# First modulation by quarters, biases summed in PSUM, another order of the x loads, and zero states left out

## The chip, the cores and the metric

One Trainium2 chip, eight cores, one launch. Every core runs the same program on its own 1536 tokens; no core waits for another. The metric is the device time of the slowest core in microseconds (us).

## What is computed

One step of a diffusion backbone with D = 1024 and a hidden width of 2816. A layer is: a SwiGLU block, a mixer (bidirectional retention and spatial gating), a second SwiGLU block. Each reads its input through an RMS norm that is scaled and shifted by rows computed from a conditioning vector:

```python
mod_ctx = (jax.nn.silu(c_ctx)[None, :] @ w_ada[l] + b_ada[l]).reshape(1, N_MOD, D_MODEL)
mod_lat = (jax.nn.silu(c) @ w_ada[l] + b_ada[l]).reshape(Bs, N_MOD, D_MODEL)
...
hh = _rms(x, g_norm[0]) * (1 + mo(1)) + mo(0)
x = x + 0.5 * mo(2) * _rms(_swiglu(hh, w_ffn1_in, w_ffn1_out), g_norm[1])
...
# retention, chunk by chunk, forward, and backward on the flipped sequence
o = (jnp.einsum('bhij,bhje->bhie', scores, vc)
     + jnp.einsum('bhid,bhde->bhie', qc * q_dec, S))
S = S * chunk_dec + jnp.einsum('bhjd,bhje->bhde', kc * k_dec, vc)
```

New requests (prompts of 256 tokens, two chunks each) start from S = 0 in both directions.

## The kernel before

The 1536 tokens of a core are 12 chunks of 128 tokens. Chunks 0 to 7 are one group (G=0: a latent image, or four prompts), chunks 8 to 11 are two prompts (G=1: 8 and 9, 10 and 11). Activations stand feature-major in hT (8 blocks of 128 features by 1536 tokens, bf16), and tiles of 512 tokens (t = 0, 1, 2) go through the products. L is the block: 0 the first SwiGLU, 1 the mixer, 2 the second SwiGLU.

The order of all work is written by hand in the function order: it calls on(name, ...) for each step, and each engine's program executes its own part of the steps in that order. So an engine never overtakes: an instruction that waits holds up all that is behind it on its engine. Banks of PSUM (eight of 128x512 f32) are given out in turn by banks.take.

Weights come as 1 MB blocks (512 KB in bf16), one DMA each, into twelve slots W0 to W11, in the order of first use. Pool issues them: twelve at the start, and later each one as soon as the slot's last reader is done, at the step where that is due; Pool also makes rstd = (mean square + eps) ** -0.5 of every chunk (two small instructions, L1245 and L1248), in order with the loads. SyncE issues x, the tables and the rows. Both DMA queues share the core's 16 DMA engines.

The prologue, up to the first product of the first SwiGLU:

- setup: tables, masks, and three rows (g_norm, bias of scale, bias of shift) broadcast over 128 partitions by f32 products with a row of ones (RG, RA, RB); RA becomes (1+bias)*g.
- ada0: eight ada blocks (r=1 scale in W0 to W3, r=0 shift in W4 to W7), each 8 products of 256 columns (L516), into PSUM; VectorE adds them into RA and RB (L981, L984, L989).
- sq(0,c): the square of chunk c on ScalarE (L804), then rstd on Pool. pre(0,c): VectorE makes t1 = x*rstd*RA (L1013) and xn = t1+RB (L1019). T(0,c): eight transposes on TensorE (L598) and one copy into hT on ScalarE (L813).
- ada(r): the modulation rows for the other users (both the group's and the context's), 32 small products of 32x256, which read the same blocks W0 to W7 and free the slots; VectorE adds biases and norms from quad (L1000, L1006), SyncE stores them (L1339) and loads them again as rows broadcast over partitions (L1325).
- hid(0,j,t): 16 products of 512 columns with W of w1 j, a silu on ScalarE (L834), a product on VectorE (L1052). The first is hid(0,0,0), the second group of tokens begins with hid(0,0,1).

In the mixer's retention, UB(c) and uf(c) make a chunk's contribution k^T v to the backward and forward state (four products of 256 columns); VectorE sums it with the decayed state (L1093, four instructions of 128x256, for chunks that begin a sequence with a factor of zero); ScalarE casts the state that enters the chunk to bf16 (L856 backward, L870 forward); o(c) sums three products per head into PSUM: scores by v, decayed q by the forward state, decayed q by the backward state.

Of the kernel before, what the change touches and what calls it, by code (L numbers as in the profile page):

```python
# [146 lines left out]
def order(on):  # L147
# [4 lines left out]
    on("ada0")  # L152
    on("pre", 0, 0)
    for c in range(4):
        on("pre", 0, c + 1)
        on("T", 0, c)
        if c < 2:
            on("ada", c)
        on("sq", 0, c + 4)
    for i, (j, t) in enumerate([(j, 0) for j in range(4)] + [(j, t) for j in range(8) for t in range(2) if j > 3 or t]):  # L160
        if i < 3:
            on("pre", 0, i + 5)
        elif 11 <= i < 15:
            on("pre", 0, i - 3)
        on("hid", 0, j, t)
        if i < 4:
            on("T", 0, i + 4)
        elif 12 <= i:
            on("T", 0, i - 4)
        if 7 <= i < 11:  # L170
            on("sq", 0, i + 1)
        if i == 11:
            on("ada", 2)
    for j in range(8):
        on("hid", 0, j, 2)
# [157 lines left out]
def build_program():  # L333
# [21 lines left out]
    with es:  # L355
# [49 lines left out]

        def v_(c):
# [70 lines left out]

        def before_b(c_):
# [30 lines left out]
        def pe_prog(pe):  # L509
# [37 lines left out]
            def setup():  # L547
# [5 lines left out]
                for nm, row in (("RG", RG), ("RA", RA), ("RB", RB)):  # L553
                    b, before = banks.take2((nm + "_ps",), (nm + "0",))
                    for half in range(2):
                        for w in m.need("pe", ("ld_mod0",), ("onesf",), *before):
                            pe.wait_ge(*w)
                        mm(ps[:, b + half, :], onesf, row[0:1, half * 512:(half + 1) * 512], True, True, *([(nm + "_ps",)] if half else []))
# [5 lines left out]
            def ada0():  # L564

                for r in (1, 0):
                    b, before = banks.take2(("mod_ps", r), ("mod_read", r))
                    for q in range(4):
                        nm = ("ada", r, q)
                        w = W(nm)  # L570
                        out = ps[:, b + q // 2, (q % 2) * 256:(q % 2) * 256 + 256]
                        for k in range(8):
                            for x in m.need("pe", *before, ("w", nm), ("cT128",)):
                                pe.wait_ge(*x)
# [997 lines left out]
```

## Time and profile before

| | |
|---|---|
| time of the runs | 1290.54 us median of 2 (1289.14 to 1291.94) |
| profiled execution | 1291.05 us; spans of the cores 1281.9 to 1289.5 us, the slowest (core 7) is the profiled one |
| granted TensorE clock, mean of the span | 0.977 |
| busy: PE, DVE, ACT, POOL | 94%, 44%, 29%, 17% |
| chain that ended last | PE 86%, DMA 5%, DVE 4%, ACT 2% |
| DMA share in slices 1 to 4 (of 40) | 8, 9, 9 and 1 tenths |
| PE busy in slices 1 to 4 | 5, 3, 9 and 9 tenths |

PE is TensorE (PEld its weight loads), DVE VectorE, ACT ScalarE, POOL GpSimd, SP SyncE; L with a number is a line of the kernel. A slice is 32.2 us. The clock is given as a share of 2.4 GHz; 0.50 is the 1.2 GHz level. SPq, POOLq and ACTq rows are DMA issues.

### The profile page before, as it was taken

To read this page: it belongs to the slowest core of one execution; us is meant where nothing else is said; L and a number is where in the kernel's file an instruction comes from. 1 tells how busy PE (TensorE), PEld (TensorE's weight loads), DVE (VectorE), ACT (ScalarE), POOL (GpSimd) and SP (SyncE) were. 2 spreads that over 40 slices of the span, in tenths; PEclk is the share of its full clock that TensorE was granted. 3 is DMA by queue.
4 is the path that set the end of the run, shared out by engine and by line. 5 is a ranking of instruction groups with operands and counts; after the bars stand their busy time and mean duration, and the time that the engine had idled before them with its cause. 6 is when DMAs were issued, how large, how long until landed. Compare 5 with 4: busy or idle time off the path is not lost.

```text
span 1289.5 us, 17684 instructions; the slowest of 8 cores (1281.9 to 1289.5 us)
## 1 busy us (share of the span) xinstructions
PE 1211.1 (94%) x6321; PEld 578.3 (45%) x6321; DVE 564.1 (44%) x865; ACT 378.6 (29%) x557; POOL 224.1 (17%) x395
## 2 busy tenths in 40 slices
PE   5399999999999889999999988998999999999997
PEld 2244444444444444554444434554444444444443
DVE  3544122221453786987533486466435221121232
ACT  3233111111221444883211253362123211111111
POOL 2310111110112212342000242222112010000000
PEclk9699999999999998999999999999999999999999
DMA  8991799999236955039453559769966373331332
GB/s 146 219 200 36 114 165 172 170 143 194 86 118 154 200 119 126 17 73 196 68 89 66 112 167 201 127 134 158 158 137 148 83 130 51 55 57 51 116 114 98
DMA packets 44987, 160.17 MB, mean 124 GB/s; under 512 B 5779, under 2 KB 5979, under 8 KB 44894
## 3 DMA queue, kind: packets, MB, share of 16 engines
q0 software_dynamic: 27312, 97.66, 46.4%
q1 hardware_dynamic: 15862, 55.10, 14.1%
q10 hardware_dynamic: 1728, 6.29, 1.3%
q8 instruction: 52, 0.85, 0.3%
q14 instruction: 33, 0.27, 0.1%
HBM read 231.44 MB, written 25.24 MB: 199 GB/s over the span
## 4 chain that ended last, share of the span: by engine, by line
PE 86%; DMA 5%; DVE 4%; ACT 2%; issue 2%; POOL 1%; ACTq 0%; DVEq 0%; SPq 0%; POOLq 0%
PE ps L516 84%; DMA sb_U<-x_in 2%; DMA sb_W<-w_all 2%; PE ps L598 1%; DVE sb_Sb L1093 1%; PE ps L672 0%; DVE sb_t L1013 0%; POOL sb_rst L1248 0%; ACT sb_Sfbf L870 0%; ACT sb_U L856 0%; PE ps L708 0%; POOL sb_rst L1245 0%; DVE sb_t L1038 0%; DVE sb_xn L1019 0%; POOL sb_W L1237 0%
## 5 line engine op out<-in xcount | busy, mean ns | idle before, releaser
L516 PE MATMUL ps<-sb_hT,sb_W 128*128 128x512 bf16 x2688 | 596.5, 381 | 5.5 <-ACT sb_hT L813 5.5
L516 PEld LDWEIGHTS ps<-sb_hT,sb_W 128*128 128x128 bf16 x2688 | 261.7, 98 | 316.0 <-issue 11.5
L516 PE MATMUL ps<-sb_W,sb_U 128*128 128x512 bf16 (+1 forms) x1312 | 285.4, 379 | 16.0 <-DMA sb_W<-w_all 15.0
L1052 DVE TENSOR_TENSOR sb_U<-sb_tmp,ps 128x512 bf16<-128x512 f32 x132 | 90.6, 687 | 318.4 <-PE ps L516 296.6
L516 PEld LDWEIGHTS ps<-sb_W,sb_U 128*128 128x128 bf16 x1312 | 129.6, 99 | 165.6 <-issue 18.4
L1237 POOL DMA_DIRECT2D sb_W<-w_all x186 | 100.6, 550 | 593.6 <-PE ps L516 570.7
L516 PE MATMUL ps<-sb_W,sb_hT 128*128 128x512 bf16 x768 | 179.2, 389 | 13.9 <-DVE sb_Sb L1093 5.1
L834 ACT ACTIVATE sb_tmp<-ps 128x512 f32<-128x512 f32 x132 | 78.8, 597 | 328.6 <-PE ps L516 320.7
L516 PEld LDWEIGHTS ps<-sb_W,sb_hT 128*128 128x128 bf16 x768 | 75.1, 100 | 103.6 <-issue 24.7
L1038 DVE SCALAR_TENSOR_TENSOR sb_t<-ps,sb_rst,sb_RG 128x1024 f32<-128x1024 f32 x35 | 44.9, 1284 | 146.9 <-POOL sb_rst L1248 146.1
L827 ACT ACTIVATE sb_junk<-ps 128x1024 bf16<-128x1024 f32 x35 | 35.8, 1024 | 197.1 <-PE ps L516 197.1
L516 PE MATMUL ps<-sb_U,sb_W 128*128 128x512 bf16 x384 | 86.8, 379 | 0.6 <-DVE sb_W L1180 0.6
L1245 POOL TENSOR_SCALAR sb_rst<-sb_ssq 128x1 f32<-128x1 f32 x72 | 21.8, 303 | 347.5 <-ACT sb_junk L827 208.9
L913 ACT ACTIVATE sb_tmp<-ps 128x512 f32<-128x512 f32 x48 | 28.6, 597 | 126.3 <-PE ps L516 126.0
L516 PEld LDWEIGHTS ps<-sb_U,sb_W 128*128 128x128 bf16 x384 | 37.5, 98 | 46.2 <-issue 1.1
L1248 POOL TENSOR_TENSOR sb_rst<-sb_rst,sb_cols 128x1 f32<-128x1 f32 x72 | 50.4, 699 | 10.7 <-POOL sb_rst L1245 0.2
L813 ACT ACTIVATE sb_hT<-ps 128x1024 bf16<-128x1024 bf16 x36 | 36.7, 1020 | 41.7 <-PE ps L598 41.5
L1204 DVE TENSOR_TENSOR sb_tmp<-sb_tmp,ps 128x512 f32<-128x512 f32 x24 | 16.5, 687 | 67.3 <-PE ps L516 67.3
L1041 DVE TENSOR_TENSOR sb_xb<-sb_xb,sb_t 128x1024 f32<-128x1024 f32 x35 | 42.9, 1226 | 6.4 <-DVE sb_t L1038 6.4
L516 PE MATMUL ps<-sb_U 128*128 128x256 bf16 (+1 forms) x240 | 37.2, 264 | 3.4 <-ACT sb_xb L900 1.2
L598 PE MATMUL ps<-sb_identB,sb_xn 128*128 128x128 bf16 x288 | 23.0, 225 | 15.2 <-DVE sb_xn L1019 15.2
L1019 DVE TENSOR_TENSOR sb_xn<-sb_t,sb_RB 128x1024 bf16<-128x1024 f32 x28 | 34.3, 1226 | 4.3 <-DVE sb_t L1013 2.7
(141 smaller groups left out, 754.1 us busy)
## 6 DMA issues: line engine op xcount, KB each, us to landing
sb_W<-w_all POOLq DMA_DIRECT2D x186, 512.0 KB, 11.7
xs<-sb_xb SPq DMA_DIRECT2D x24, 512.0 KB, 2.9
sb_xb<-xs SPq DMA_DIRECT2D x24, 512.0 KB, 4.2
sb_U<-x_in SPq DMA_DIRECT2D x12, 512.0 KB, 23.8
sb_xb<-x_in SPq DMA_DIRECT2D x12, 512.0 KB, 5.4
y_out<-sb_xb SPq DMA_DIRECT2D x11, 512.0 KB, 2.9
sb_RG<-rows_s SPq DMA_DIRECT2D x7, 512.0 KB, 8.7
st_out<-sb_Sb ACTq DMA_DIRECT2D x6, 512.0 KB, 8.1
```

Of the source, the lines that this page charges most:

```text
L516: ins = pe.matmul(out, lhsT=lhsT, rhs=rhs, start=start, stop=stop)
L598: ins = pe.transpose(out=out[:, k * 128:(k + 1) * 128], in_=src[:, k * 128:(k + 1) * 128], identity=identB[:])
L813: a.activation(out=hT[:, :, cidx * 128:(cidx + 1) * 128], in_=src.rearrange("p (k q) -> p k q", q=128), func=AF.Copy).then_inc(*m.up("act_ ...
L827: a.activation(out=two(junk[:]), in_=pair(b), func=AF.Square, scale=1.0 / 32, accum_out=ssq[:, n:n + 1]).then_inc(*m.up("act_tile", ("post ...
L834: a.activation(out=tmp3[:, i, :], in_=ps[:, banks.at(("a_ps", L, j, t)), :], func=AF.Silu).then_inc(*m.up("act_tile", ("silu", L, j, t)))
L913: a.activation(out=tmp3[:, i, :], in_=ps[:, banks.at((f"g{nm}_ps", e, t)), :], func=AF.Sigmoid).then_inc(*m.up("act_tile", (f"sig_{nm}", e ...
L1019: v.tensor_tensor(out=xn[:, n % 2, :], in0=t1[:], in1=RB_(L, cidx)[:], op=ALU.add).then_inc(*m.up("dve_tile", ("xn", L, cidx)))
L1038: v.scalar_tensor_tensor(out=two(t1[:]), in0=pair(b), scalar=rst[:, n:n + 1], in1=two(RG[:]), op0=ALU.mult, op1=ALU.mult).then_inc(*m.up(" ...
L1041: v.tensor_tensor(out=x, in0=x, in1=t1[:], op=ALU.add).then_inc(*m.up("dve_tile", ("x", L, cidx)))
L1052: v.tensor_tensor(out=hidden[:, j, t * 512:(t + 1) * 512], in0=tmp3[:, i, :], in1=ps[:, banks.at(("b_ps", L, j, t)), :], op=ALU.mult).then ...
L1237: g.dma_start(out=Wt[i % NSLOT][:], in_=w_all[WIDX[key]]).then_inc(*m.up(f"w{i % NSLOT}", ("w", name), step=16))
L1248: g.tensor_tensor(out=col, in0=col, in1=half[:, 0:1], op=ALU.pow).then_inc(*m.up("pool_tile", done))
```

## The change

What it does:

1. The prologue's order is another. ada1 (the scale part) first, then ada(1), which frees W0 to W3; then scale(c) for chunks 0 to 3: x is multiplied in place by rstd and RA. Then four times ada0(q), Tq(q): the shift of 256 features is made in PSUM, VectorE adds it to those features of the four chunks straight from PSUM (xn4: two chunks in xn, two in t1), eight transposes, one copy into hT (the last quarter's in two halves, ScalarE and VectorE). RB is filled from PSUM on the side. hid(0,0,0) waits for its blocks of features by quarters.
2. The bias of scale and of shift is no longer broadcast and added by other engines: mod begins each sum in PSUM with a product of the row of ones and the bias.
3. x0 to x3 are asked for in a row, ahead of quad; x4 to x7 each when w1 of j = 0 to 3 has landed. In before, x1 to x3 are issued when ada block (1,3) has landed, x4 to x7 when (0,0) has.
4. ada(0) stands behind hid(0,0,0). sq, pre and T of chunks 4 to 7 stand between the hid steps of t=0, of which there are now five (j = 0 to 4) instead of four ahead of hid(0,0,1). What DVE and SP do with an ada row is a step of its own, row.
5. ScalarE makes lg before it copies wspT and RG, and cT32 at the end of setup.
6. Zero states: with zero_f true for chunks 8 and 10 and zero_b for 9 and 11, the product with that state, its cast, the decayed q for it, and the multiplication by a factor of zero in the state update are left out; the update is one copy from PSUM.

```diff
-    on("ada0")
-    on("pre", 0, 0)
+    on("ada1")
+    on("ada", 1)
     for c in range(4):
-        on("pre", 0, c + 1)
-        on("T", 0, c)
-        if c < 2:
-            on("ada", c)
-        on("sq", 0, c + 4)
-    for i, (j, t) in enumerate([(j, 0) for j in range(4)] + [(j, t) for j in range(8) for t in range(2) if j > 3 or t]):
-        if i < 3:
-            on("pre", 0, i + 5)
-        elif 11 <= i < 15:
+        on("scale", c)
+    for q in range(4):
+        on("ada0", q)
+        on("Tq", q)
+        if q == 1:
+            on("row", 1)
+    for i, (j, t) in enumerate([(j, 0) for j in range(5)] + [(j, t) for j in range(8) for t in range(2) if j > 4 or t]):
+        if 11 <= i < 15:
             on("pre", 0, i - 3)
         on("hid", 0, j, t)
+        if i == 0:
+            on("ada", 0)
+            on("row", 0)
         if i < 4:
-            on("T", 0, i + 4)
+            on("sq", 0, i + 4)
+            on("pre", 0, i + 4)
+        if 1 <= i < 5:
+            on("T", 0, i + 3)
...
+            def mod(r, q, row, out, before, *names):
+
+                nm = ("ada", r, q)
+                w = W(nm)
+                for x in m.need("pe", ("ld_mod0",), ("onesf",), *before):
+                    pe.wait_ge(*x)
+                mm(out, onesf, row[0:1, q * 256:(q + 1) * 256], True, False)
+                for k in range(8):
+                    for x in m.need("pe", ("w", nm), ("cT128",)):
+                        pe.wait_ge(*x)
+                    mm(out, cT128[:, k, :], w[:, k * 256:(k + 1) * 256], False, k == 7, *(names if k == 7 else []))
...
+            def ada0(q):
+                qs = slice(q * 256, (q + 1) * 256)
+                shift = ps[:, banks.at(("mod_ps", 0, q)), 0:256]
+                for cidx in range(4):
+                    for w in m.need("dve", ("mod_ps", 0, q), ("xs", cidx)):
                         v.wait_ge(*w)
+                    v.tensor_tensor(out=xn4(cidx)[:, qs], in0=xst[:, cidx, qs], in1=shift, op=ALU.add).then_inc(*m.up("dve_tile", ("xnq", cidx, q)))
...
+                if zero_b(cidx) if d else zero_f(cidx):
+                    for w in m.need("dve", (psn, cidx), prev, *frees):
+                        v.wait_ge(*w)
+                    v.tensor_copy(out=two(S_out(n)), in_=pair(b)).then_inc(*m.up("dve_tile", done))
+                    return
...
-                load_xst(0)
+                for i in range(4):
+                    load_xst(i)
                 for w in m.need("sp", ("quad0",)):
                     s.wait_ge(*w)
                 for q in range(4):
                     s.dma_start(out=quad[32 * q:32 * q + 2].rearrange("p r e -> p (r e)"), in_=quad_d[q]).then_inc(*m.up("ld_quad", ("ld_quad",), step=16))
-                for w in m.need("sp", ("w", ("ada", 1, 3))):
-                    s.wait_ge(*w)
-                for i in range(1, 4):
-                    load_xst(i)
-                for w in m.need("sp", ("w", ("ada", 0, 0))):
-                    s.wait_ge(*w)
-                for i in range(4, 8):
-                    load_xst(i)
+                for i in range(4):
+                    for w in m.need("sp", ("w", ("w1", 0, i))):
+                        s.wait_ge(*w)
+                    load_xst(4 + i)
```

TensorE's order of instructions in before, from the shift's last two blocks (W6, W7) to the first hid steps; the products with cT32 between the transposes are the two ada steps:

```order
L516 MATMUL ps<-sb_W6,sb_U 128x256 x8
L516 MATMUL ps<-sb_W7,sb_U 128x256 x8
L598 MATMUL ps<-sb_identB,sb_xn 128x128 x8
...
L598 MATMUL ps<-sb_identB,sb_xn 128x128 x16
L516 MATMUL ps<-sb_hT,sb_W8 128x512 x16
L598 MATMUL ps<-sb_identB,sb_xn 128x128 x8
L516 MATMUL ps<-sb_hT,sb_W9 128x512 x16
```

The same engine and place in the changed kernel, from the shift's third block on (RB is the bias row, xn and t1 hold the four chunks):

```order
L531 MATMUL ps<-sb_RB,sb_U 128x256
L531 MATMUL ps<-sb_W6,sb_U 128x256 x8
L609 MATMUL ps<-sb_identB,sb_xn 128x128 x4
L609 MATMUL ps<-sb_identB,sb_t1 128x128 x4
L531 MATMUL ps<-sb_RB,sb_U 128x256
L531 MATMUL ps<-sb_W7,sb_U 128x256 x8
L609 MATMUL ps<-sb_identB,sb_xn 128x128 x4
L609 MATMUL ps<-sb_identB,sb_t1 128x128 x4
L531 MATMUL ps<-sb_hT,sb_W8 128x512 x16
...
L531 MATMUL ps<-sb_hT,sb_W9 128x512 x16
L634 MATMUL ps<-sb_identB,sb_xn 128x128 x8
```

The products of a quarter of the shift now stand behind the transposes of the quarter before, and the transposes of all four chunks stand ahead of the first hid step.

SyncE's queue in before, from the last table to the first rows that are stored:

```order
L1307 DMA sb_U<-rows 128x512
L1297 DMA sb_U<-x_in 128x1024
L1312 DMA sb_xb<-quad 2x3840 x4
L1297 DMA sb_U<-x_in 128x1024 x7
L1339 DMA rows_s<-sb_Sb 2x256 x8
```

And in the changed kernel:

```order
L1384 DMA sb_U<-rows 128x512
L1374 DMA sb_U<-x_in 128x1024 x4
L1390 DMA sb_xb<-quad 2x3840 x4
L1374 DMA sb_U<-x_in 128x1024 x4
L1416 DMA rows_s<-sb_Sb 2x256 x8
```

Three loads of x have moved ahead of the four of quad.

## Rows read from the trace of the kernel before

**Rows 1.** Windows of core 7: busy by engine, clock, DMA share, GB/s
```profile
32.00:64.00 32.00, 12.82 (x128) 8.11 (x128) 18.30 (x26) 8.74 (x14) 12.37 (x19) 0.61 1.02 219
...
44.00:48.00 4.00, 1.34 (x8) 0.69 (x6) 0.00 (x0) 1.15 (x2) 0.78 (x2) 0.50 1.00 218
```

**Rows 2.** The chain that ended last: start, duration, what
```profile
33.07 30.83 DMA sb_U<-x_in
...
66.24 5.50 PE ps L516 x16
...
76.08 3.45 PE ps L516 x16
...
79.98 3.45 PE ps L516 x16
...
85.15 32.33 PE ps L516 x176
```

**Rows 3.** DMA issues of SyncE, and x0's time from issue to landing
```profile
6.21 0.69 SPq L1297 DMA_DIRECT2D sb_U<-x_in  x1
7.01 2.86 SPq L1312 DMA_DIRECT2D sb_xb<-quad  x4
...
26.78 7.54 SPq L1297 DMA_DIRECT2D sb_U<-x_in  x7
...
sb_U<-x_in SPq DMA_DIRECT2D x1, 512.0 KB, 24.3
```

**Rows 4.** Timeline: squares of x1, x2, x3 and Pool's second rstd step
```profile
41.43 1.06 ACT L804 ACTIVATE sb_junk<-sb_U 128x1024 bf16<-128x1024 f32 x1 [9.40 <-DMA sb_U<-x_in]
...
45.76 1.06 ACT L804 ACTIVATE sb_junk<-sb_U 128x1024 bf16<-128x1024 f32 x1 [3.17 <-DMA sb_U<-x_in]
...
47.44 0.56 POOL L1248 TENSOR_TENSOR sb_rst<-sb_rst,sb_cols 128x1 f32<-128x1 f32 x1
...
50.42 1.06 ACT L804 ACTIVATE sb_junk<-sb_U 128x1024 bf16<-128x1024 f32 x1 [3.52 <-DMA sb_U<-x_in]
```

**Rows 5.** Timeline: products of the last block of the shift
```profile
47.52 1.86 PE L516 MATMUL ps<-sb_W,sb_U 128*128 128x256 bf16 x8 [2.66 <-DMA sb_W<-w_all]
```

**Rows 6.** Timeline: f32 products of setup, and ada(0), ada(1)
```profile
10.74 3.78 PE L516 MATMUL ps<-sb_RG,sb_U 1*128 1x512 f32 x4
...
53.99 1.90 PE L516 MATMUL ps<-sb_W,sb_cT 128*32 128x256 bf16 x32
...
56.64 1.06 PE L516 MATMUL ps<-sb_W,sb_cT 128*32 128x256 bf16 x32
```

**Rows 7.** Timeline: pre's first step, a 256-column PSUM operand, Pool's loads
```profile
50.29 1.28 DVE L1013 SCALAR_TENSOR_TENSOR sb_t<-sb_U,sb_rst,sb_RA 128x1024 f32<-128x1024 f32 x1
...
56.16 0.42 DVE L1000 SCALAR_TENSOR_TENSOR sb_Sb<-ps,sb_xb 128x256 f32<-128x256 f32 x1 [0.55 <-PE ps L516]
...
59.48 4.33 POOL L1237 DMA_DIRECT2D sb_W<-w_all  x8
```

**Rows 8.** Timeline of G=1's retention: states of chunks 10 to 8, o(8)
```profile
785.23 0.60 PE L516 MATMUL ps<-sb_U 128*128 128x256 bf16 x4 [1.19 <-DVE sb_Sa L1093]
...
794.90 0.60 PE L516 MATMUL ps<-sb_U 128*128 128x256 bf16 x4
...
797.39 1.66 DVE L1093 SCALAR_TENSOR_TENSOR sb_Sb<-sb_Sa,sb_cc,ps 128x256 f32<-128x256 f32 x4 [4.18 <-PE ps L516]
...
798.79 0.60 PE L516 MATMUL ps<-sb_U 128*128 128x256 bf16 x4
...
802.30 1.89 PE L516 MATMUL ps<-sb_W,sb_hT 128*128 128x512 bf16 x8 [2.91 <-DVE sb_Sb L1093]
...
818.44 5.34 PE L516 MATMUL ps<-sb_W,sb_hT 128*128 128x512 bf16 x24 [1.06 <-DVE sb_U L1052]
...
823.62 0.27 PE L516 MATMUL ps<-sb_U 128*128 128x256 bf16 x1
...
824.82 0.27 PE L516 MATMUL ps<-sb_U 128*128 128x256 bf16 x1
```

More of the change, by code:

```diff
@@ L173, in order @@
             on("ada", 2)
+            on("row", 2)
     for j in range(8):
@@ L552, in setup @@
                     mm(ps[:, b, g * 128:(g + 1) * 128], wsp_n[:, g, :], identB[:], True, True, *([("wspT_ps",)] if g == 3 else []))
[L553 to L558, printed above, removed]
+                b, before = banks.take2(("RG_ps",), ("RG0",))
+                for half in range(2):
+                    for w in m.need("pe", ("ld_mod0",), ("onesf",), *before):
+                        pe.wait_ge(*w)
+                    mm(ps[:, b + half, :], onesf, RG[0:1, half * 512:(half + 1) * 512], True, True, *([("RG_ps",)] if half else []))
                 b, before = banks.take(("rs_ps",), ("C",))
@@ L562, in setup @@
                 mm(ps[:, b, :], ones, wspT[:].rearrange("p g i -> p (g i)"), True, True, ("rs_ps",))
[L564 to L574, printed above, removed]
-                            mm(out, cT128[:, k, :], w[:, k * 256:(k + 1) * 256], k == 0, k == 7, *([("mod_ps", r, q // 2)] if k == 7 and q % 2 else []))
+            def mod(r, q, row, out, before, *names):
[8 more added lines that the diff above has]
+                    mm(out, cT128[:, k, :], w[:, k * 256:(k + 1) * 256], False, k == 7, *(names if k == 7 else []))
@@ L993, in ada, with row @@
+            def row(r):
                 i = r // 3
@@ L1212, in gates @@
                     gain(G, e + 2)
-            steps = {"setup": setup, "ada0": ada0, "ada": ada, "pre": pre, "post": post, "hid": hid, "K": K, "UB": UB, "q": q, "qa": qa, "qd": qd, "uf": uf, "sc": sc, "o": o, "rg": rg_, "vst": vst, "vn": vn, "sp": sp, "gates": gates}
+            steps = {"setup": setup, "ada1": ada1, "scale": scale, "ada0": ada0, "Tq": Tq, "row": row, "pre": pre, "post": post, "hid": hid, "K": K, "UB": UB, "q": q, "qa": qa, "qd": qd, "uf": uf, "sc": sc, "o": o, "rg": rg_, "vst": vst, "vn": vn, "sp": sp, "gates": gates}
             order(lambda name, *a: steps[name](*a) if name in steps else None)
@@ L1407, in end @@
                     s.wait_ge(*w)
-            steps = {"setup": setup, "ada": ada, "pre": pre, "post": post, "K": K, "vn": vn, "y": y, "end": end}
+            steps = {"setup": setup, "row": rows, "pre": pre, "post": post, "K": K, "vn": vn, "y": y, "end": end}
             order(lambda name, *a: steps[name](*a) if name in steps else None)
```

136 lines of the change are left out of this document (93 added, 43 removed).

## Prediction, written before the changed kernel ran

> **What bounds the kernel now.** The page first: TensorE is busy for 94% of the span and 86% of the chain that ended last is its own, so what matters is where TensorE waits. The slices show two such places, the first two slices (the prologue) and, by less, the stretch around 770 to 880 us. The windows view says how empty the prologue is: from 32 to 64 us TensorE works 12.8 of 32 us at a granted clock of 0.61, and at 44 to 48 us the clock is 0.50, the 1.2 GHz level, while the DMA share is full [rows 1]. The chain of waits says why: it runs over DMA, first of weights, from 33.1 to 63.9 us over a load of x, and then over a square and a copy into hT on ScalarE, after which the first hid step starts at 66.24 us [rows 2]. So the prologue is fed by DMA, and what lies behind the last byte that is really needed is the tail. What is needed for the first hid step (512 tokens) is x of chunks 0 to 3, the eight ada loads and w1 of j=0. The rest of the kernel, from 85.15 us on [rows 2], is not touched until the retention stage of G=1.
>
> **When the inputs land, after.** Two DMA queues run side by side, weights (Pool's) and x (SP's). Before, x0 was issued at 6.21 us and landed 24.3 us later, at 30.5 [rows 3]. The squares on ScalarE, which wait for x, put x1 at 41.4, x2 at 45.7 and x3 at 50.4 [rows 4]. The spacing is 4.3 and 4.7 us, but 10.9 between x0 and x1, although x1 was issued at 26.78, before x0 had landed [rows 3]. Between them in SP's queue lie only the four loads of quad [rows 3], so I charge them the extra 6.3 us. After, x1 to x3 are issued directly behind x0 and quad behind x3. With 4.6 us for each, x3 lands at 30.5+13.8 = 44.3 us. If quad is not the reason, it stays at 50.4; these are the ends. The Trainium skill ("DMA: Bandwidth & Descriptors", Why a DMA increments its semaphore by 16 and not by 1) says that a SP load of few partitions goes to as few engines, the lowest-numbered. By it the 2-partition quad loads of 30 KB put 60 KB on each of two engines, where an x load puts 32 KB on each of sixteen, an estimate of about two x loads; the trace agrees with 6.3 us.
>
> The weights stay where they are: the last ada load of shift is used at 47.52 us [rows 5], and x3 exchanged for quad makes no more than some tenths. The reader is to note that after, x3 and not the weights opens the last part.
>
> **From x3 to the first hid step, after.** From x2's row: the square starts at 45.76, the second Pool step of its rstd starts at 47.44 and takes 0.56 [rows 4], so rstd is there 2.3 us after landing. Then scale(3) on VectorE, 1.28 us for 128x1024 [rows 7] and 0.1 to start: 3.7. Then ada0(0): four 128x256 operations with a PSUM operand, each by the 0.42 us of the nearest row [rows 7]: 1.7, and 0.3 for the last two transposes: 5.7 us. The shift product of quarter 0 was made long before.
>
> Here the written order costs. TensorE takes ada0(0), Tq(0), ada0(1), Tq(1) and so on in order, and Tq(0) waits for VectorE's additions of quarter 0. So the product of quarter 1, whose weights landed before those used at 47.52 us [rows 5], is made only behind Tq(0), and VectorE's quarter 1 waits for it. Each of three quarters is then a round trip: bias 0.85 us (two 512-column f32 products, with their start, took 3.78, so about 1.7 each, and half of one is 0.85 [rows 6]), eight products 1.86 [rows 5], VectorE 1.7, two hand-overs 0.25 and the last transposes 0.25: 4.9 us at the 1.2 GHz level (granted 0.5). At 2.4 GHz such products follow each other by 0.11 (823.62 to 824.82 us in eleven steps, [rows 8]), eight take 1.03 with the last one's tail, and the bias I halve to 0.43: 3.5 us.
>
> Which level? At 0.50 since 44 us or longer [rows 1]; the 32 small products at 54 us took 1.90 us and the same 32 at 56.6 took 1.06 [rows 6], so some us of nearly unbroken work raised it. In the round trips TensorE works about three quarters of the time. I take two quarters at the low level and the third at the high one: 13.3 us. The first hid step starts at 44.3+5.7+13.3 = 63.3 us, 2.9 earlier than before. All low it is 64.8, one low 61.9.
>
> VectorE also has row(1) between quarters 1 and 2, two operations of 0.42: it lies beside TensorE's next product (1.5 us or more). It waits for quad, which lands by about 44.3+6.3 = 50.6, and is needed at 55. If quad came after 57, everything would wait for it.
>
> **From the first hid step on.** Before, the four hid steps of tokens 0 to 511 began at 66.24 and the step of the next tokens at 85.15 [rows 2]; the same step with one more of t=0 in front of it is due at 85.15+3.45 = 88.6. After, I add up: hid(0,0,0) 3.5 at the high clock (5.5 at the low one, [rows 2]); ada(0), which before lay ahead of the start, 1.06 [rows 6]; hid(0,1,0) 3.45. Then T(0,4) must wait. Pool first waits for ada(0) to free four slots, issues four loads (8 took 4.33 us, so 2.2 [rows 7]), and only then makes rstd 4 (1.0); VectorE's pre(0,4) takes 2.6 more. That is 2.2+0.1+1.0+0.1+2.6 = 6.1 behind ada(0), and TensorE has 3.45 of work: a wait of 2.7 us. Four T of 0.45 (79.98-76.08-3.45) and three hid of 3.45 [rows 2]: 12.2. The copy of T(0,7) before the next hid 1.4, and 0.5 for T(0,6) and T(0,7), whose squares now stand behind the silus. Sum 24.8: the step starts at 88.1, a gain of 0.5 us. With the round trips hidden behind VectorE's own 1.7 a quarter and row(1) the start would be at 56.0, ten us earlier than before; the round trips take seven of them and the wait at T(0,4) 2.7.
>
> x4 to x7 now wait each for a w1 load, the four of which land at 4.6 us steps behind 47.5, by 66; x7 lands 4.6 later, at about 70, and its square is wanted at about 80. The DMAs for chunks 8 to 11 are issued some us later too; before, the DMA engines are down to a tenth from 97 us on (the page's fourth slice), and pre(0,8) is wanted at 88.1+6x3.45 = 109. I cost both at nothing; the cover is 5 us or more, and behind the four hid steps that PSUM's eight banks let TensorE run ahead.
>
> The biases cost nothing apart from the above: two 1024-column rows leave the setup on TensorE (four products of 1.7, 6.8 us) and four quarters enter it before weights that are not there yet. The silu table is already in when the hid steps begin, which hides too.
>
> **Zero states.** Each of chunks 8 to 11 loses four of twelve products at 0.11 us [rows 8]: 16 x 0.11 = 1.75 us, all on TensorE's path. State updates 8 to 11 each become one copy, by the nearest row (1.28 for 1024 columns, [rows 7]) against 1.66 [rows 8]. Chunk 9's backward copy on ScalarE goes away, so its state update does not start at 797.39 but behind its own products, at 794.90+0.6; the one of chunk 8 then waits for the products of 798.79+0.5 and ends 1.66 later, at 801.0, where TensorE before went on at 802.30: with a hand-over 1.1 of the 2.91 us of wait [rows 8]. The wait of 1.19 at 785.23 loses 0.4; that of 1.06 at 818.44, behind the forward update of chunk 8, loses 0.4, and its twin of chunk 10 as much, perhaps less. Sum 3.9 us; ends 1.75 (products alone) and 5.
>
> **Sum.** The profiled execution took 1291.05 us, half a us above the median. 1291.05-0.5-3.9 = 1286.6.
>
> **Rivals.** *The clock stays low through the prologue.* For it speaks that the first hid step before, behind light work, took 5.5 us and not 3.5 [rows 2]. The start comes 1.5 later and the first hid step takes 2.0 more: 1290.1. The Trainium skill ("TensorE: Matmul & The Clock Gate", HAM oscillation) has it that work in pieces with waits between them falls back to the low level each time; here the waits are those of a round trip. Chance 0.15.
> *x3 lands no earlier*, because both queues share what the DMA engines give and not because of quad. Every us of landing is a us of the end: 1286.6+6.1 = 1292.7, slower than before. This decides from x3 at 44.3+4.4 = 48.7 us on. Against it stands the even spacing of all other loads. Chance 0.13.
> *Less in the way*: T(0,4) does not wait and one quarter only is low: 1286.6-2.7-1.4 = 1282.5 (2.7 the wait, 1.4 a quarter at the high level). Chance 0.17.
> *The prologue gives its ten us*: the round trips are hidden, the start is at 56.0, 1286.6-7.3 = 1279.3. The written order speaks against it. Chance 0.03.
> The forecast, a prologue that gives within 3 us of nothing and 2 to 5 us from the zero states, has 0.52.
>
> **How the numbers follow.** The range reaches from 1280.5 (the third rival with zero states at 5 and some tenths) to 1293.5 (the second): about 0.85 of the chance lies in it, without the fourth and the tails. 2% is 26 us, about what can be told from no change, and no case comes near it: faster 0.02, same 0.96, slower 0.02.
>
> **What would show it.** The square of x3 at 44.4 us; four rounds of product, addition and transposes on TensorE, 3.5 to 4.9 us apart; the first hid step at 61 to 65; a wait of 2 to 3 us at the first T; hid(0,0,1) at 88; in the retention stage of G=1 a stretch 4 us shorter. The prediction is wrong if x3 lands after 49 us, if the rounds take under 3 us, or if any wait on quad or on the late x appears.

## The result, and the profile after

The changed kernel took 1292.84 us (median of 43 runs), the kernel before 1290.62 in the same session; the ratio is 1.0018 with a 95% interval of 1.0012 to 1.0023: 2.3 us slower, where 4 us faster were forecast. Some executions of any kernel are slower by some per cent on some of the cores; the ratios leave these out, the medians take them in.

| | before | after |
|---|---|---|
| spans of the cores | 1281.9 to 1289.5 | 1287.6 to 1290.9 |
| first hid step, mean of the cores (earliest to latest) | 63.0 (60.0 to 66.2) | 62.1 (60.0 to 64.8) |
| hid(0,0,1), mean; before with one more hid step in front | 82.2 + 3.45 = 85.7 | 90.2 |
| wait of TensorE at q(0,0) | 2.23 | 5.23 |
| from q(0,0) to the first products of G=1, mean | 289.6 | 290.9 |
| G=1, from the wait of 4.49 before its first products to that of 2.28 behind its last, mean (least to most) | 106.9 (106.1 to 107.8) | 100.8 (100.8 to 100.9) |

So in the mean of the cores 4.5 us are lost by 90 us, 3.0 at q(0,0) and 1.2 between there and G=1, and 6.0 are won in G=1: 2.7 lost in all, beside 2.3 by the runs. Of the 6.0, 0.8 come from four cores of before in which the products behind the wait of 2.91 us [rows 8] ran in part at the low clock: 0.83 to 0.87 in the ten us behind it. In core 7, whose rows are shown, G=1 took 106.1. The slowest core of after is core 0, and the rows of after are its own, where nothing else is said. ScalarE's square there shows when x3 landed (before: [rows 4]):

```profile
43.07 1.06 ACT L856 ACTIVATE sb_junk<-sb_U 128x1024 bf16<-128x1024 f32 x1 [3.84 <-DMA sb_U<-x_in]
```

x3 is there at 43.1 and no longer at 50.4. Then TensorE's timeline, from the transposes of quarter 0 (L609) to hid(0,0,1):

```profile
47.18 0.70 PE L609 MATMUL ps<-sb_identB,sb_xn 128*128 128x128 bf16 x4 [14.23 <-DVE sb_xn L1049]
47.84 0.70 PE L609 MATMUL ps<-sb_identB,sb_t 128*128 128x128 bf16 x4
48.47 1.22 PE L531 MATMUL ps<-sb_RB,sb_U 1*128 1x256 f32 x2
49.62 1.89 PE L531 MATMUL ps<-sb_W,sb_U 128*128 128x256 bf16 x8
52.18 0.70 PE L609 MATMUL ps<-sb_identB,sb_xn 128*128 128x128 bf16 x4 [0.68 <-DVE sb_xn L1049]
...
53.48 1.22 PE L531 MATMUL ps<-sb_RB,sb_U 1*128 1x256 f32 x2
...
58.48 1.22 PE L531 MATMUL ps<-sb_RB,sb_U 1*128 1x256 f32 x2
...
63.36 4.77 PE L531 MATMUL ps<-sb_hT,sb_W 128*128 128x512 bf16 x16
68.06 1.06 PE L531 MATMUL ps<-sb_W,sb_cT 128*32 128x256 bf16 x32
69.05 3.63 PE L531 MATMUL ps<-sb_hT,sb_W 128*128 128x512 bf16 x16
75.64 0.79 PE L634 MATMUL ps<-sb_identB,sb_xn 128*128 128x128 bf16 x8 [2.97 <-DVE sb_xn L1087]
76.23 5.16 PE L531 MATMUL ps<-sb_hT,sb_W 128*128 128x512 bf16 x16
...
91.24 1.02 PE L531 MATMUL ps<-sb_hT,sb_W 128*128 128x512 bf16 x4 [1.26 <-ACT sb_hT L865]
```

TensorE stood idle for 14.23 us before the first transposes. The three rounds behind them (bias, product, addition, transposes) are 5.0 us apart, one like the other; the first hid step takes 4.7 us, and after a wait of 2.97 at T(0,4) the third takes 5.0, where 3.45 is its time at the high clock. The windows view of the same core (window and length, then busy us and count of PE, PEld, DVE, ACT, POOL, then granted clock, DMA share, GB/s) has only the low level, 0.50, from 48 to 63.3 us:

```profile
48.00:63.30 15.30, 13.28 (x58) 6.38 (x57) 5.03 (x15) 4.20 (x7) 0.00 (x0) 0.50 1.03 205
```

The second place is the first chunk of G=0's retention, 400 us behind the change of the prologue. There q(0,0) is the product that makes q of chunk 0. First the row of before, core 7, then that of after, both TensorE's timeline at the first product of q(0,0):

```profile
484.21 3.57 PE L516 MATMUL ps<-sb_W,sb_hT 128*128 128x512 bf16 x8 [2.23 <-DVE sb_Sb L1093]
```

```profile
489.86 3.57 PE L531 MATMUL ps<-sb_W,sb_hT 128*128 128x512 bf16 x8 [5.23 <-DVE sb_Sb L1166]
```

All eight cores have it. VectorE's timeline shows what is waited for, the two backward states made last (chunk 1, then chunk 0):

```profile
484.95 1.66 DVE L1166 SCALAR_TENSOR_TENSOR sb_Sb<-sb_Sa,sb_cc,ps 128x256 f32<-128x256 f32 x4 [1.17 <-ACT sb_U L910]
487.95 1.66 DVE L1166 SCALAR_TENSOR_TENSOR sb_Sb<-sb_Sb,sb_cc,ps 128x256 f32<-128x256 f32 x4 [1.34 <-ACT sb_U L910]
```

The product starts when the second of them ends (489.6); before, it went on behind the first. q needs neither state; what it needs is that its bank is free. By kernel.py it always gets bank 7. But the products with k, UB, stand in banks given out in turn from a counter (the ring), the new prologue takes another number of banks, and from hid(0,8,0) on the ring stands two banks back: so bank 7 last held UB(0), which the update of chunk 0 reads, and no longer UB(1). In G=1 the same two banks help: for q(1,8) bank 7 last held what the state update of chunk 8 reads [rows 8, the wait of 2.91 at 802.30], and now TensorE does not wait there. Two runs below test this. The state stage of G=1 after, to be read against [rows 8] (L1159 is the copy that takes the place of an update):

```profile
791.46 0.60 PE L531 MATMUL ps<-sb_U 128*128 128x256 bf16 x4 [1.17 <-DVE sb_Sa L1159]
...
805.46 1.89 PE L531 MATMUL ps<-sb_W,sb_hT 128*128 128x512 bf16 x8
...
821.43 5.34 PE L531 MATMUL ps<-sb_W,sb_hT 128*128 128x512 bf16 x24 [0.89 <-DVE sb_U L1120]
```

### The profile page after: what moved, and what is told of

Same layout as the page of the kernel before. It is cut to its first block, busy times and chain, and to the rows that moved or that the text cites. A ratio compares the mean times of both kernels' runs of the same rounds, so it can differ in the third digit from the quotient of the medians.

```text
span 1290.9 us, 17663 instructions; the slowest of 8 cores (1287.6 to 1290.9 us)
## 1 busy us (share of the span) xinstructions
PE 1216.0 (94%) x6313; PEld 578.3 (45%) x6313; DVE 558.8 (43%) x859; ACT 373.8 (29%) x556; POOL 217.8 (17%) x393
## 4 chain that ended last, share of the span: by engine, by line
PE 87%; DVE 4%; DMA 3%; issue 2%; ACT 2%; POOL 1%; SPq 1%; DVEq 0%; POOLq 0%; ACTq 0%
PE ps L531 85%; DMA sb_U<-x_in 3%; PE ps L634 1%; DVE sb_t L1081 0%; POOL sb_rst L1323 0%; PE ps L609 0%; PE ps L711 0%; DVE sb_xn L1087 0%; POOL sb_rst L1320 0%; DVE sb_Sb L1166 0%; PE ps L750 0%; DVE sb_t L1106 0%; SPq L1374 0%; POOL sb_W L1312 0%; ACT sb_Sfbf L926 0%
## 5 line engine op out<-in xcount | busy, mean ns | idle before, releaser
L1312 POOL DMA_DIRECT2D sb_W<-w_all x186 | 100.6, 549 | 614.5 <-PE ps L531 591.6
L865 ACT ACTIVATE sb_hT<-ps 128x1024 bf16<-128x1024 bf16 x32 | 32.6, 1020 | 40.1 <-PE ps L634 40.1
L1081 DVE SCALAR_TENSOR_TENSOR sb_t<-sb_xb,sb_rst,sb_RA 128x1024 f32<-128x1024 f32 x20 | 25.7, 1284 | 17.9 <-POOL sb_rst L1323 16.7
L1087 DVE TENSOR_TENSOR sb_xn<-sb_t,sb_RB 128x1024 bf16<-128x1024 f32 x24 | 29.4, 1226 | 3.3 <-DVE sb_t L1081 1.9
```

Of the source, the lines that this page charges most:

```text
L865: a.activation(out=hT[:, :, cidx * 128:(cidx + 1) * 128], in_=src.rearrange("p (k q) -> p k q", q=128), func=AF.Copy).then_inc(*m.up("act_ ...
L1081: v.scalar_tensor_tensor(out=t1[:], in0=x, scalar=rst[:, n:n + 1], in1=RA_(L, cidx)[:], op0=ALU.mult, op1=ALU.mult).then_inc(*m.up("dve_ti ...
L1087: v.tensor_tensor(out=xn[:, n % 2, :], in0=t1[:], in1=RB_(L, cidx)[:], op=ALU.add).then_inc(*m.up("dve_tile", ("xn", L, cidx)))
L1312: g.dma_start(out=Wt[i % NSLOT][:], in_=w_all[WIDX[key]]).then_inc(*m.up(f"w{i % NSLOT}", ("w", name), step=16))
```

## Experiments: what each part is worth

**The zero states alone**, in the kernel before (the sixth part of the change, nothing else).

> The kernel before with the zero states left out and nothing else of the change. Theory 1: sixteen products fewer (1.75 us) and 2.1 us of shorter waits (the wait of 2.91 us for the state of chunk 8 goes to 1.8, the ones of 1.19 and 1.06 lose 0.4 each), 3.9 us faster than before, 1286.7. Rival: the waits close up elsewhere, since TensorE then runs earlier into the same VectorE work, and only the products count: 1.5 to 1.8 us faster, 1289.

Measured: 1286.51 us, ratio 0.9981 [0.9971, 0.9991], 2.4 us faster. In core 7 the stretch of G=1 is 102.9 us and not 106.1, so 3.1 by the trace: 1.75 for the products, the rest from waits. The mean of the cores fell by 3.7 (106.9 to 103.2), since only one of them now has the low clock behind the wait. TensorE of its core 7, the product of q(1,8) and the next wait:

```profile
797.79 1.89 PE L520 MATMUL ps<-sb_W,sb_hT 128*128 128x512 bf16 x8 [2.24 <-DVE sb_Sb L1109]
...
813.76 5.34 PE L520 MATMUL ps<-sb_W,sb_hT 128*128 128x512 bf16 x24 [0.89 <-DVE sb_U L1063]
```

The wait of 2.91 lost 0.67, not 1.1, and that of 1.06 lost 0.17, not 0.4; over the stretch the waits of TensorE fell by 1.4 us, where 2.1 were counted. By the runs the gain lies between the two sizes that were named, nearer to the smaller.

**The order of x alone**, in the kernel before:

```diff
-                load_xst(0)
+                for i in range(4):
+                    load_xst(i)
...
-                for w in m.need("sp", ("w", ("ada", 1, 3))):
-                    s.wait_ge(*w)
-                for i in range(1, 4):
-                    load_xst(i)
```

> The kernel before with one edit: x1, x2 and x3 are asked for directly behind x0 and ahead of quad; all else as before. Theory: x3 lands at about 43 and not at 50.4 us, but the first hid step does not start earlier, because the copy of the fourth chunk into hT stands on ScalarE behind the square of x6, which lands as late as before, since the same bytes are ahead of it: within 1 us of before. Rival (x3 binds, and the order of x alone gives what its landing gives): up to 6 us faster, 1283 us. Second rival (a later quad delays the biases or rows): 1 to 3 us slower.

Measured: 1289.87 us, 1.0001 [0.9990, 1.0011]. x3 came at 42.7, and it was worth nothing: the first hid step starts at 62.9 in the mean of the cores, before at 63.0. Two timelines show why. ScalarE of core 3, x6's square and the copy of chunk 3 into hT behind it; and TensorE of core 1, where the fourth T waits for VectorE:

```profile
62.45 1.06 ACT L804 ACTIVATE sb_junk<-sb_U 128x1024 bf16<-128x1024 f32 x1 [2.40 <-DMA sb_U<-x_in]
...
63.50 1.00 ACT L813 ACTIVATE sb_hT<-ps 128x1024 bf16<-128x1024 bf16 x1
```

```profile
62.36 1.01 PE L598 MATMUL ps<-sb_identB,sb_xn 128*128 128x128 bf16 x8 [2.79 <-DVE sb_xn L1019]
```

Before, then, x3 was in no core what the start waited for. What bound was, in some cores, x6, and in the others VectorE, which had four chunks of 2.6 us (and the rows) to do behind the last shift product, from 49.2 on. This is what the quarters are made to break up. The rows on which the forecast stood say the same for core 7: the load in the chain of [rows 2] landed at 63.9, 13.5 us behind x3's square at 50.4 [rows 4]. It was x6, as ScalarE's timeline of before, core 7, shows, with the copy of chunk 3 behind its square:

```profile
64.03 1.06 ACT L804 ACTIVATE sb_junk<-sb_U 128x1024 bf16<-128x1024 f32 x1 [1.67 <-DMA sb_U<-x_in]
65.09 1.01 ACT L813 ACTIVATE sb_hT<-ps 128x1024 bf16<-128x1024 bf16 x1
```

**Quad back between x0 and x1**, in the changed kernel:

```diff
-                for i in range(4):
-                    load_xst(i)
+                load_xst(0)
                 for w in m.need("sp", ("quad0",)):
...
+                for i in range(1, 4):
+                    load_xst(i)
```

> The changed kernel with the four loads of quad asked for between x0 and x1, as before, and x1 to x3 directly behind them. Theory 1 (quad holds up the x loads behind it): x1, which lands at about 33.5 us in the changed kernel, lands at 39 to 41, x3 at about 49 instead of 43.1, the first hid step starts about 6 us later and the time grows by 5 to 6 us, to 1298. Rival (x0 to x3 come earlier only because they are asked for earlier): x3 stays within a us of 43, and the time at 1293.

Measured: 1.0066 [1.0051, 1.0080] of before, so 6.2 us over the changed kernel. ScalarE of core 5, the squares of x0, x1 and x3:

```profile
28.89 1.06 ACT L856 ACTIVATE sb_junk<-sb_U 128x1024 bf16<-128x1024 f32 x1 [2.76 <-DMA sb_U<-x_in]
...
37.65 1.06 ACT L856 ACTIVATE sb_junk<-sb_U 128x1024 bf16<-128x1024 f32 x1 [7.61 <-DMA sb_U<-x_in]
...
47.55 1.06 ACT L856 ACTIVATE sb_junk<-sb_U 128x1024 bf16<-128x1024 f32 x1 [3.94 <-DMA sb_U<-x_in]
```

x0 to x1 is 8.8 us here and 4.4 in the changed kernel (29.10 to 33.52 in core 0); in core 7 it is 10.1 and 4.8. So the 120 KB of quad cost 4 to 5 us, about as much as one x load of 512 KB. In the new prologue x3 does bind, so this is paid in the time. The 6.2 us of the ratio are more than it, but the interval reaches down to 4.3.

**The bank ring, in both directions.** In the changed kernel the ring is moved on by two at hid(0,8,0); in the kernel before it is set back by two (six on, of eight), with 6 for 2 in the same edit:

```diff
             def on(name, *args):
                 slots.stage += 1
+                if (name, *args) == ("hid", 0, 8, 0):
+                    banks.i += 2
```

> The changed kernel, with the counter that gives out PSUM banks moved on by two at step hid(0,8,0), so that from there on every tile stands in the bank that it has in the kernel before. In the changed kernel TensorE waits 5.23 us for a state update (VectorE) at its first product of the q step, where before it waited 2.23. Theory 1 (bank phase): bank 7, which that product is given, was last used by UB(0) instead of UB(1), because the prologue takes banks in another number. Then the wait is 2.2 us again here, 3.0 less; the first q product of G=1 stands behind the state of chunk 8 again and waits 1.5 to 2 us (0 in the changed kernel, 2.9 before): net 1.0 to 1.5 us faster than the changed kernel, about 1291.5. Theory 2 (the state updates come later because of the changed order on VectorE): the wait stays at 5.2 and the time at 1292.8.

> The kernel before, with the ring of PSUM banks set two banks back at hid(0,8,0), where it stands in the changed kernel from there on; nothing else differs. Theory: the wait of TensorE at q(0,0) for VectorE's backward state goes from 2.23 to about 5.2 us, as in the changed kernel, and in the retention stage of G=1 the wait of 2.9 us in front of the first q product of chunk 8 goes away: net within 0.7 us of the kernel before. Rival (the ring costs in all, and the G=1 stage gained only by the zero states): 3 us slower than before, ratio 1.0023.

Measured: the ring in the kernel before, 1291.37 us, 1.0012 [1.0001, 1.0022]; the changed kernel with the ring of before, 1293.12, 1.0029 [1.0017, 1.0041]. TensorE at q(0,0), first the kernel before with the moved ring, core 7, then the changed one, core 7, which also has the wait at q(1,8) again:

```profile
484.19 2.29 PE L516 MATMUL ps<-sb_W,sb_hT 128*128 128x512 bf16 x5 [5.23 <-DVE sb_Sb L1095]
```

```profile
486.03 3.57 PE L531 MATMUL ps<-sb_W,sb_hT 128*128 128x512 bf16 x8 [2.23 <-DVE sb_Sb L1168]
...
803.59 1.89 PE L531 MATMUL ps<-sb_W,sb_hT 128*128 128x512 bf16 x8 [2.24 <-DVE sb_Sb L1168]
```

The place of the ring alone makes the wait of 5.23, and takes away the one at q(1,8). The two waits are shown. Their net is smaller than their sizes: in the kernel before the moved ring costs 3.0 at q(0,0) and gives 2.8 in G=1 (mean of the cores 106.9 to 104.0). It costs another 0.9 between the two places (289.6 to 290.5 in the mean), and which wait grows there is open. The sum, +1.1, agrees with the first ratio (1.5 us, interval 0.1 to 2.8). In the changed kernel the ring of before gives back 3.0 and 0.7 (290.9 to 290.2) and costs 2.6 in G=1 (100.8 to 103.5): the second kernel should be 1.1 us faster than the changed one. But its runs came out 1.4 us slower, and their interval begins at 1.0017, where 1.0009 was due. This remainder stays open; the two were timed in different sessions, between which the kernel before itself moved from 1290.6 to 1288.8, so that only the ratios can be compared.

**The new prologue without the zero states.**

> The changed kernel with the zero-state part taken out again: the prologue and the order of x as in the changed kernel, all states computed as before. Theory (the parts are apart and add up): the changed kernel is 2.2 us slower than before, zero states alone gave 2.4, so the prologue with the banks that it shifts costs 4.6 us: ratio 1.0036. Rival (the zero states give the 3.9 us of the prediction beside the new prologue, and less beside the old one only because the state updates stood on other banks): 1.0047, 6.1 us over before. Second rival: the two share a cost and the prologue alone is within 2.5 us of before.

Measured: ratio 1.0053 [1.0034, 1.0071], 6.8 us slower than before. The parts as read in its own traces, in the mean of the cores, are 4.0 by hid(0,0,1), 3.0 at q(0,0), 1.2 from there to G=1, and 2.5 won in G=1: 5.7 us, 1.0044. The theory's 4.6, these 5.7 and the rival's 6.1 are all in the interval, the second rival is not. The prologue with its banks does cost. Against the first rival stand the traces: the zero states take 3.6 us from the stretch of G=1 beside the new prologue (104.4 to 100.8) and 3.7 beside the old one, so they are worth about the same in both.

## Experiments: why the new prologue is late

**TensorE kept busy until x3 is there**, in the changed kernel, in Tq ahead of the transposes of quarter 0:

```diff
+                        for n in range(48 if q == 0 else 0):
...
+                            mm(ps[:, b, :], cT128[:, 0, :], W(("ada", 0, 0))[:, 0:512], True, True)
```

> The changed kernel with 48 more products of 128x512 bf16 in front of the transposes of quarter 0, into the PSUM bank that these transposes then overwrite; the kernel's result is unchanged, the products are extra work that lies where TensorE waits for x3. What it tells apart: whether the rounds of the prologue take 5.0 us because TensorE stands at the 1.2 GHz level there. Theory (clock): with TensorE busy until x3 has landed the rounds run at the high level, 3.5 us apart and not 5.0, the first hid step takes 3.5 and not 4.7 us and starts about 4.5 us earlier, unless the 48 products (about 20 us at the low level, 10 at the high) still run when VectorE has finished quarter 0; 1292.8 - 5.5 = 1287.5 us. Rival (the hand-overs between the engines set the rounds, not TensorE's clock): rounds stay at 5 us, the time at 1293 or above it by whatever the extra products push the start.

Measured: 1292.51 us, 1.0022 [1.0012, 1.0031]: no gain, and yet the run that settles the question, since x3 does not land at one time in all cores. In core 6 it was there before the extra products ended and TensorE had no wait; in core 7 they ended 3.8 us too soon. TensorE's timelines, core 6 and then core 7:

```profile
42.88 0.69 PE L531 MATMUL ps<-sb_RB,sb_U 1*128 1x256 f32 x2
43.51 1.05 PE L531 MATMUL ps<-sb_W,sb_U 128*128 128x256 bf16 x8
...
46.42 0.69 PE L531 MATMUL ps<-sb_RB,sb_U 1*128 1x256 f32 x2
...
53.65 3.40 PE L531 MATMUL ps<-sb_hT,sb_W 128*128 128x512 bf16 x15
```

```profile
47.30 0.60 PE L613 MATMUL ps<-sb_identB,sb_xn 128*128 128x128 bf16 x4 [3.84 <-DVE sb_xn L1053]
...
48.59 1.22 PE L531 MATMUL ps<-sb_RB,sb_U 1*128 1x256 f32 x2
49.74 1.89 PE L531 MATMUL ps<-sb_W,sb_U 128*128 128x256 bf16 x8
...
53.60 1.22 PE L531 MATMUL ps<-sb_RB,sb_U 1*128 1x256 f32 x2
...
63.48 6.19 PE L531 MATMUL ps<-sb_hT,sb_W 128*128 128x512 bf16 x16
```

The rounds are 3.54 us in the one and 5.01 in the other, with the same work and the same waits of 0.68 in them; the windows view of 44 to 62 us gives core 6 a granted clock of 1.00 and core 7 one of 0.62, as the stretch ahead of its fall is in it; from 48.6 on it has 0.50. The first hid step starts at 53.7 and at 63.5. Core 2 had no wait either, and its three rounds are 3.54 too. Between the two kinds stand cores 0, 4 and 5, with waits of 1.2 to 1.6 ahead of the transposes: their first round was high and their last low. So the clock, and neither the hand-overs nor VectorE, makes 5.0 of 3.5. The time did not move because the slowest core sets it, and in cores 1, 3 and 7, with waits of 3.5 to 3.8, the clock fell ahead of the first round's product and all rounds ran low, as in the changed kernel. By the Trainium skill ("TensorE: Matmul & The Clock Gate", HAM oscillation) bursts with waits between them fall back to the low level each time. Core 7 agrees: it fell behind 3.84 us, and its rounds never left the low level. Core 6 does not: it kept the high level over three waits of 0.68 us, and here the measurement decides.

**Chunk 4 ahead of the first hid step**, in the changed kernel:

```diff
+    on("sq", 0, 4)
+    on("pre", 0, 4)
     for i, (j, t) in enumerate(...)
...
-        if i < 4:
-            on("sq", 0, i + 4)
-            on("pre", 0, i + 4)
+        if i < 3:
+            on("sq", 0, i + 5)
+            on("pre", 0, i + 5)
```

> The changed kernel with the square and pre of chunk 4 put ahead of the first hid step in the written order, and those of chunks 5 to 7 one step earlier each. Theory: the wait of 2.97 us at T(0,4) goes away, and with it the fall of the clock that made the next hid step 5.16 us and not 3.45: -4.5 us in every core, 1288.3 us. Rival (the wait is Pool's: its four weight loads, which wait for ada(0), stand ahead of rstd 4 whatever VectorE does): the wait shrinks by no more than 1 us, 1292 us. Second rival: VectorE's pre(0,4) comes ahead of the last quarters and makes them late; first hid step 2.6 us later, 1290 to 1293 us.

Measured: 1288.23 us, 0.9993 [0.9983, 1.0002]; 3.2 us better than the changed kernel. TensorE of core 2, the second hid step, T(0,4) and the third:

```profile
70.19 3.63 PE L533 MATMUL ps<-sb_hT,sb_W 128*128 128x512 bf16 x16
73.65 0.61 PE L636 MATMUL ps<-sb_identB,sb_xn 128*128 128x128 bf16 x8
74.10 3.62 PE L533 MATMUL ps<-sb_hT,sb_W 128*128 128x512 bf16 x16
```

No wait, and the third hid step at 3.45. hid(0,0,1) comes at 84.5 in the mean of the cores, 5.7 before that of the changed kernel, of which 1.1 were there at the first hid step already: 4.6 from this edit, as theory had it (3.2 by the runs). The rival's outcome, a wait shorter by 1 us at most, did not come, because the edit moves Pool's rstd 4 ahead of its four loads as well. That the wait itself was Pool's is right: in the changed kernel, core 0, its four loads (L1312) lie from 69.65 to 71.8, rstd 4 behind them, and VectorE, which makes the input of T(0,4), waits for it:

```profile
69.65 2.12 POOL L1312 DMA_DIRECT2D sb_W<-w_all  x4 [22.16 <-PE ps L531]
72.88 1.28 DVE L1081 SCALAR_TENSOR_TENSOR sb_t<-sb_U,sb_rst,sb_RA 128x1024 f32<-128x1024 f32 x1 [3.14 <-POOL sb_rst L1323]
```

**The shift products ahead**, in the changed kernel, where the product of each quarter was made:

```diff
-                b, before = banks.take(("mod_ps", 0, q), ("mod_read", 0, q))
-                mod(0, q, RB, ps[:, b, 0:256], before, ("mod_ps", 0, q))
+                for i in (0, 1, 2) if q == 0 else (3,) if q == 1 else ():
+                    b, before = banks.take(("mod_ps", 0, i), ("mod_read", 0, i))
+                    mod(0, i, RB, ps[:, b, 0:256], before, ("mod_ps", 0, i))
```

> The changed kernel, but TensorE makes the shift of quarters 0, 1 and 2 ahead of the first transposes and quarter 3 behind the first, so that VectorE finds each quarter ready. Theory 1 (the round trips cost the prologue its gain): in the changed kernel the four rounds are 5.0 us apart; here VectorE sets the pace with 1.4 us a quarter and row(1), and the first hid step starts at about 54 us instead of 63.4 (core 0), 9 to 10 us earlier; the time falls by 8 to 10 us, to about 1284. Rival (the late bytes set it: w1, x4 and later): the first hid step starts early but stands at its weights or at T(0,4) longer, and less than 4 us are left, 1289 or more. A third way: row(1) waits for quad and holds VectorE up; then a wait of some us stands in front of the additions of quarter 2.

Measured: 1282.74 us, 0.9952 [0.9940, 0.9964]: 6.2 us faster than before, 8.5 than the changed kernel. TensorE of core 1 from the last product of shift on:

```profile
49.35 1.89 PE L531 MATMUL ps<-sb_W,sb_U 128*128 128x256 bf16 x8
51.03 0.63 PE L610 MATMUL ps<-sb_identB,sb_xn 128*128 128x128 bf16 x4
...
53.17 0.63 PE L610 MATMUL ps<-sb_identB,sb_t 128*128 128x128 bf16 x4
53.74 4.00 PE L531 MATMUL ps<-sb_hT,sb_W 128*128 128x512 bf16 x16
```

Three quarters of transposes follow each other without a wait. The first hid step starts at 51.4 in the mean of the cores, 10.8 earlier than in the changed kernel, although the clock is still low (0.50 from 44 to 54 us in core 1). It was the written order that made a round trip of each quarter.

## Putting it together

> The changed kernel with four edits: the shift products of quarters 0, 1 and 2 made ahead of the transposes of quarter 0 and that of quarter 3 right behind them (as in e3_ahead); pre of chunk 4 ahead of the first hid step (as in e6_pre4); the ring of banks moved on by two at hid(0,8,0), so that q(0,0) waits for VectorE's update of chunk 1 and not of chunk 0, and by six at the last UB, so that G=1 has the banks of the changed kernel. Theory (the three costs are apart and add up): e3_ahead's 1282.7, less 3 of q(0,0) and up to 4.5 of T(0,4): 1276 to 1279 us, 0.990 of the kernel before. Rival (with the round trips hidden T(0,4) has no wait of that size left to take away, or what is won is waited for again later): 1281 to 1283 us.

> e8_best without its second edit, the earlier pre of chunk 4: shift products of quarters 0 to 2 ahead of the transposes, and the two moves of the bank ring. It tells what the earlier pre is worth once the round trips are gone. In e8_best the wait at T(0,4) was still 0.8 to 3.8 us, with further ones at the next T, where e6_pre4 had none. Theory (with the round trips hidden VectorE itself is late at T(0,4), and an earlier place in the order helps it by nothing): 1279.5 us, as e8_best. Rival (the two edits add up and e3_ahead alone was lucky): 1283 us, 4 us over e8_best.

> e8_best with 14 more products of 128x512 bf16 in front of the transposes of quarter 0, into the bank that these overwrite: extra work, the same result. TensorE waits 5.5 us there for VectorE in e8_best (late cores) and comes out at the low clock, so that 6.2 us of transposes and products and part of the first hid step run low. Theory: TensorE keeps the high clock where the products end less than about 1.5 us before the transposes are due, as in the cores of e5_warm that had no wait or one of 1.2 us (rounds 3.5 us apart there, 5.0 in the others): the first hid step starts 2 to 3 us earlier, 1277.5 us. Rival (VectorE and the landing of x3 set the start of everything behind, and T(0,4) waits the longer): as e8_best, 1279.7 us; slower than it by up to 2 us if the products run at the low clock and end late.

| kernel | us | ratio to before | first hid, hid(0,0,1), means |
|---|---|---|---|
| products ahead (above) | 1282.74 | 0.9952 [0.9940, 0.9964] | 51.4, 78.9 |
| with the ring at q(0,0) as before, and in G=1 as after | 1280.83 | 0.9929 [0.9917, 0.9942] | 52.2, 79.7 |
| with chunk 4 ahead too | 1279.67 | 0.9928 [0.9915, 0.9940] | 51.6, 79.2 |
| with 14 extra products too | 1281.29 | 0.9930 [0.9917, 0.9942] | 50.8, 78.9 |

The ring is worth another 3 us, which is its wait; TensorE of core 5 in the third of these kernels:

```profile
479.68 1.89 PE L533 MATMUL ps<-sb_W,sb_hT 128*128 128x512 bf16 x8 [2.23 <-DVE sb_Sb L1173]
```

The third kernel is the best that was run, 9.3 us faster than before, though the second and the fourth are as good within the intervals. The 1276 to 1279 of its theory were just missed. Chunk 4 ahead, worth 3.2 us beside late rounds, is worth nothing here, and the 14 products nothing either, as their rival had it: they bring the first hid step 0.7 us forward, and hid(0,0,1) 0.3. Core 5 of the third kernel shows what binds now. TensorE at the second hid step, T(0,4) and T(0,7), and ScalarE at the squares of x4 and x7:

```profile
59.23 3.63 PE L533 MATMUL ps<-sb_hT,sb_W 128*128 128x512 bf16 x16
65.31 1.01 PE L637 MATMUL ps<-sb_identB,sb_xn 128*128 128x128 bf16 x8 [2.45 <-DVE sb_xn L1094]
66.12 4.79 PE L533 MATMUL ps<-sb_hT,sb_W 128*128 128x512 bf16 x16
...
80.78 0.61 PE L637 MATMUL ps<-sb_identB,sb_xn 128*128 128x128 bf16 x8 [1.56 <-DVE sb_xn L1094]
```

```profile
60.12 1.06 ACT L863 ACTIVATE sb_junk<-sb_U 128x1024 bf16<-128x1024 f32 x1 [4.10 <-DMA sb_U<-x_in]
...
75.54 1.06 ACT L863 ACTIVATE sb_junk<-sb_U 128x1024 bf16<-128x1024 f32 x1 [3.08 <-DMA sb_U<-x_in]
```

x4 is there at 60.1, and from its square to the end of its xn it is 5.1 us (62.55 + 1.28 on VectorE, then 1.23 more), so that T(0,4) can't start before 65; x5 to x7 follow at about 5 us each, one for each T. What the forecast called free, x4 to x7 behind a load of w1 each, has become the bound once the first hid step starts at 52 us. So VectorE is late at T(0,4), as the second of these expectations has it, but because of x4 and not of its own work; and a higher clock ahead of it gives nothing back. That x4 to x7 bind is read from the waits alone: an earlier request for them was not tried.

## Why the prediction was wrong, by its own steps

- **x3 at 44.3: held.** 43.1 in the profiled core, 44.5 in core 7. That quad holds up the load behind it is shown; its price was 4 to 5 us and not 6.3. The estimate of about two x loads, 9.2 us, was not borne out, and 6.3 was no agreement with it.
- **5.7 us from x3 to the first round: held** (43.07 to 48.47, 5.4).
- **The rounds: their two sizes held, the level did not.** 4.9 and 3.5 were worked out, 5.0 and 3.54 measured. "I take two quarters at the low level and the third at the high one" is the step that failed: all three were low, 14.9 us and not 13.3. The guess that the clock would rise for the third had no row behind it.
- **First hid step at 63.3, 2.9 earlier than before: the time held (63.36), the gain did not.** 66.24 was the latest of before's eight cores; in their mean the gain is 0.8. "Every us of landing is a us of the end" was argued from core 7's chain, but the load in that chain landed at 63.9 and was x6. The order of x alone shows that before, x3 bound nowhere: what the start waited for was x6 or VectorE.
- **"hid(0,0,0) 3.5 at the high clock", the third hid step at 3.45: mis-sized.** Measured 4.7 and 5.0 for the first and the third. The wait at T(0,4) was foreseen (2.7, measured 2.97), what it does to the clock behind it was not: 1.5 us, half as much again. From the first hid step to hid(0,0,1) it came to 27.9 us and not 24.8. With the two steps above this is the prologue's 4.5 us lost, where 0.5 were to be won; chunk 4 ahead gave its share back.
- **"The rest of the kernel ... is not touched until the retention stage of G=1": failed.** A prologue that takes another number of banks shifts the banks given out behind it: +3.0 at q(0,0), shown by the ring in the kernel before. It also cost about 1 us up to G=1 and gave 2.5 to 2.8 in it, which was not forecast either.
- **Zero states, 3.9 us: mis-sized.** 3.1 by core 7's trace, 3.7 in the mean of the cores, 2.4 [1.2, 3.7] by the runs. The products were counted alike (1.75), the waits gave 1.4 in core 7 and not 2.1.
- **Nothing for the late x4 to x7, the rows and quad: held** in the changed kernel, where TensorE waits for none of them; it holds no longer once the first hid step is ten us earlier.

The rival *the clock stays low* (1290.1) is what happened in the prologue, with the third hid step on top: 0.15 was too little for what the row of the first hid step of before (5.5 us) already spoke for. *The prologue gives its ten us* is what the order with the products ahead made true, by 10.8 us at the first hid step.

## What to carry to other kernels

Where one engine's program is a written order, split work only together with the order: a piece whose inputs are there early and that stands behind a wait is a round trip, and at the low clock it costs 1.4 times as much (5.0 us against 3.5). Where banks or buffers are given out in turn, a change in the number that one stage takes moves every later user; list what each later taker has to wait for, before and after. And read the start of a stage in all cores, not only in the slowest.

## What the runs showed of the hardware that was not expected

The same instruction list ran at two speeds in one execution: with no wait of TensorE before the first round it stayed at the high level through three rounds with waits of 0.68 us each, and with one of 3.84 us all three went at the low level (5.01 us each for 3.54), though TensorE had the same work and the same waits in them. With waits of 1.2 to 1.6 us before the first round it began them high and ended them low. Four small loads, 120 KB in all on two partitions each, held up the load behind them by 4 to 5 us (8.8 and 10.1 us between two landings for 4.4 and 4.8), about as long as one of 512 KB. A wait of 2.91 us in one place of before was followed by the high clock in four cores and by a partly low one (0.83 to 0.87 in the next ten us) in the other four.
